# Weight matrices laid out by the host so that each partition's part of a slab is one run in memory

## The edit

The host stores w_in, w_mem_kv and w_out with one row for each partition, slab after slab, and in a slab the 16 blocks of that partition's rows side by side. The kernel reads a slab as one stretch of columns: a partition's part of a slab of 384 columns is now one run of 16 x 384 float32 where it was 16 runs of 384. The values, the tiles in SBUF, the instructions and their order stay.

```diff
-    din("normw", [128, 16]); ...; din("w_in", [D, DIN]); ...
+    din("normw", [128, 16]); ...; din("w_in", [128, 16 * DIN]); ...
-    din("w_mem_kv", [D, 1024]); din("w_out", [D, D]); ...
+    din("w_mem_kv", [128, 16 * 1024]); din("w_out", [128, 16 * D]); ...
-    wview = {"in": dr["w_in"].rearrange("(k p) c -> p k c", p=128), "kv": dr["w_mem_kv"].rearrange("(k p) c -> p k c", p=128)}
-    wout_v = dr["w_out"].rearrange("(k p) c -> p k c", p=128)
+    wview = {"in": dr["w_in"], "kv": dr["w_mem_kv"]}
...
-                pool.dma_start(out=W[slot][:, :, 0:n], in_=wview[src][:, :, c0:c0 + n]).then_inc(...)
+                pool.dma_start(out=W[slot][:, :, 0:n], in_=wview[src][:, 16 * c0:16 * (c0 + n)].rearrange("p (k c) -> p k c", k=16)).then_inc(...)
...
-            pool.dma_start(out=rw[:], in_=wview["in"][:, :, C_BR:C_BR + 16]).then_inc(S["w_r"], up("w_r", by=16))
+            pool.dma_start(out=rw[:], in_=wview["in"][:, 16 * C_BR:16 * (C_BR + 16)].rearrange("p (k c) -> p k c", k=16)).then_inc(S["w_r"], up("w_r", by=16))
...
-                pool.dma_start(out=wo[q][:], in_=wout_v[:, :, q * 512:(q + 1) * 512]).then_inc(...)
+                pool.dma_start(out=wo[q][:], in_=dr["w_out"][:, q * 8192:(q + 1) * 8192].rearrange("p (k c) -> p k c", k=16)).then_inc(...)
...
+    def slabs(src, cuts):
+        return np.ascontiguousarray(np.concatenate([src[:, a:b].reshape(16, 128, b - a).transpose(1, 0, 2).reshape(128, -1)
+                                                    for a, b in zip(cuts[:-1], cuts[1:])], axis=1))
...
-        "w_in": w, ...
+        "w_in": slabs(w, cuts_in), ...
```

More of the change, by code:

```diff
@@ L97, in program @@
     din("s0", [16, 384, 192]); din("ckT", [16, 512, 256]); din("cv", [16, 256, 512])
-    din("normw", [128, 16]); din("memw", [128, 16]); din("w_in", [D, DIN]); din("a_vnorm_w", [1, 768])
+    din("normw", [128, 16]); din("memw", [128, 16]); din("w_in", [128, 16 * DIN]); din("a_vnorm_w", [1, 768])
     din("wsT", [128, 4, 128]); din("wsTs", [128, 4, 128]); din("biasT", [128, 6, 128]); din("biasS", [128, 6, 128])
     din("bwa", [17, 384]); din("b_onorm_w", [1, 192])
-    din("w_mem_kv", [D, 1024]); din("w_out", [D, D]); din("final_norm_w", [1, D])
+    din("w_mem_kv", [128, 16 * 1024]); din("w_out", [128, 16 * D]); din("final_norm_w", [1, D])
     dout("yp", [1024, D]); dout("ys", [128, D]); dout("mkT", [512, 256]); dout("mv", [256, 512])
     dout("sp", [384, 192]); dout("ss", [16, 384, 192]); dout("cvs", [128, 768])
-    wview = {"in": dr["w_in"].rearrange("(k p) c -> p k c", p=128), "kv": dr["w_mem_kv"].rearrange("(k p) c -> p k c", p=128)}
-    wout_v = dr["w_out"].rearrange("(k p) c -> p k c", p=128)
+    wview = {"in": dr["w_in"], "kv": dr["w_mem_kv"]}
     TILES = [(dr["xpre"], t) for t in range(8)] + [(dr["xp"], t) for t in range(8)] + [(dr["xs"], 0)]
@@ L1259, in load @@
                     pool.wait_ge(S[before[0]], at(*before))
-                pool.dma_start(out=W[slot][:, :, 0:n], in_=wview[src][:, :, c0:c0 + n]).then_inc(S[f"w{slot}"], up(f"w{slot}", name, by=16))
+                pool.dma_start(out=W[slot][:, :, 0:n], in_=wview[src][:, 16 * c0:16 * (c0 + n)].rearrange("p (k c) -> p k c", k=16)).then_inc(S[f"w{slot}"], up(f"w{slot}", name, by=16))
             def rows(i):
@@ L1451, in load_out @@
             def load_out(q):
-                pool.dma_start(out=wo[q][:], in_=wout_v[:, :, q * 512:(q + 1) * 512]).then_inc(S[f"wo{q}"], up(f"wo{q}", by=16))
+                pool.dma_start(out=wo[q][:], in_=dr["w_out"][:, q * 8192:(q + 1) * 8192].rearrange("p (k c) -> p k c", k=16)).then_inc(S[f"wo{q}"], up(f"wo{q}", by=16))
             load_out(0)
@@ L1587 @@
         w[:, c0:c0 + 384] = w[:, c0:c0 + 384][:, KPERM]
+    def slabs(src, cuts):
+        return np.ascontiguousarray(np.concatenate([src[:, a:b].reshape(16, 128, b - a).transpose(1, 0, 2).reshape(128, -1)
+                                                    for a, b in zip(cuts[:-1], cuts[1:])], axis=1))
+    cuts_in = sorted({c0 for src, c0, *_ in SLABS.values() if src == "in"} | {C_BR, DIN})
+    cuts_kv = [0, 384, 768, 1024]
     a_s = f(a_ws).reshape(4, 128, 128)
@@ L1596 @@
         "normw": np.ascontiguousarray(f(norm_w).reshape(16, 128).T), "memw": np.ascontiguousarray(f(mem_norm_w).reshape(16, 128).T),
-        "w_in": w, "a_vnorm_w": f(a_vnorm_w).reshape(1, 768), "wsT": wsT, "wsTs": wsTs,
+        "w_in": slabs(w, cuts_in), "a_vnorm_w": f(a_vnorm_w).reshape(1, 768), "wsT": wsT, "wsTs": wsTs,
         "biasT": np.ascontiguousarray(a_b[heads]), "biasS": np.ascontiguousarray(np.tile(a_b[:, 0:8], (1, 16))[heads]),
@@ L1600 @@
         "b_onorm_w": f(b_onorm_w).reshape(1, 192),
-        "w_mem_kv": f(w_mem_kv).reshape(D, 1024), "w_out": f(w_out).reshape(D, D), "final_norm_w": f(final_norm_w).reshape(1, D),
+        "w_mem_kv": slabs(f(w_mem_kv).reshape(D, 1024), cuts_kv), "w_out": slabs(f(w_out).reshape(D, D), [0, 512, 1024, 1536, 2048]), "final_norm_w": f(final_norm_w).reshape(1, D),
     }
```

## The computation

```python
h = rmsnorm(x, norm_w)                       # x: (b, t, 2048)
proj = h @ w_in                              # w_in: (2048, 5648)
a_u, a_v, a_g, b_q, b_k, b_v, b_r, b_g, x_q, x_g = jnp.split(proj, split_points(), axis=-1)
a_o = spatial_gating(a_u, rmsnorm(a_v, a_vnorm_w), a_ws, a_bs)
log_a = jax.nn.log_sigmoid(b_r @ b_wa + b_ba) / 16.0
o_b, s_new = gla(b_q, b_k, b_v, log_a, s0)   # gated linear attention, state per head
m = rmsnorm(mem, mem_norm_w) @ w_mem_kv      # w_mem_kv: (2048, 1024)
mk, mv = jnp.split(m, 2, axis=-1)
o_x = memory_attention(x_q, mk, mv)
branches = jnp.concatenate([a_o * jax.nn.silu(a_g),
                            rmsnorm(o_b, b_onorm_w) * jax.nn.silu(b_g),
                            o_x * jax.nn.silu(x_g)], axis=-1)
y = rmsnorm(x + branches @ w_out, final_norm_w)   # w_out: (2048, 2048)
```

## Baseline

| what | value |
|---|---|
| time, median of 3 (lowest, highest) | 807.98 us (807.97, 808.71) |
| the profiled execution: time, span of its slowest core | 809.01 us, 807.9 us |
| spans of the 8 cores | 792.0 to 807.9 us |
| busy PE / PEld / DVE / ACT / POOL | 691.6 / 404.6 / 292.0 / 218.0 / 221.5 us |
| DMA packets | 81901, of them 4641 under 512 B and 75826 under 2 KB |
| DMA share, 0 to 20 us / 20 to 40 us | 0.94 / 0.84 |
| DMA share, 270 to 318 / 318 to 400 us | 0.95 / 0.91 |
| PE busy, 318 to 400 / 400 to 500 / 500 to 560 us | 75.87 of 82 / 76.33 of 100 / 44.00 of 60 us |

### One profiled run, no edit

One profiled execution on the slowest core, in us unless ns is written; L12 is line 12 of the kernel. 1 busy time (PEld: TensorE's weight loads), 2 busy tenths in 40 slices (PEclk: granted clock), 3 DMA queues, 4 the chain that ended last, 5 costly groups with the idle time before them and its releaser, 6 DMA issues.

```text
span 807.9 us, 12230 instructions; the slowest of 8 cores (792.0 to 807.9 us)
## 1 busy us (share of the span) xinstructions
PE 691.6 (86%) x4417; PEld 404.6 (50%) x4417; DVE 292.0 (36%) x513; ACT 218.0 (27%) x451; POOL 221.5 (27%) x290
## 2 busy tenths in 40 slices
PE   0567769799999999999976797695989999999995
PEld 0323246456766567555544464463656554444442
DVE  0543646674100203325241231342343455342434
ACT  3051644352012212110121323212962121101012
POOL 7141253211000203644534362533222110000001
PEclk9988859999999999999997898897999999999998
DMA  9843080795440598994977368779931961352522
GB/s 208 177 161 143 4 273 37 92 189 62 88 67 1 84 169 143 163 158 128 167 150 97 40 77 118 107 118 121 167 53 38 226 109 73 110 202 105 208 105 105
DMA packets 81901, 97.77 MB, mean 121 GB/s; under 512 B 4641, under 2 KB 75826, under 8 KB 77106
## 3 DMA queue, kind: packets, MB, share of 16 engines
q0 software_dynamic: 60272, 44.11, 41.0%
q1 hardware_dynamic: 21570, 52.87, 19.7%
HBM read 125.18 MB, written 15.89 MB: 175 GB/s over the span
## 4 chain that ended last, share of the span: by engine, by line
PE 64%; DMA 15%; ACT 7%; issue 5%; DVE 5%; POOL 4%; SPq 0%; DVEq 0%; ACTq 0%; POOLq 0%
PE P L313 22%; PE P L684 15%; PE P L319 12%; DMA ss<-S0f 8%; PE P L407 3%; DMA xf<-xpre 2%; PE P L341 2%; PE T L330 2%; DMA ck<-ckT 1%; DMA cv<-cv 1%; ACT junk L710 1%; POOL Sb L1393 1%; PE P L432 1%; ACT L754 1%; PE P L667 1%
## 5 line engine op out<-in xcount | busy, mean ns | idle before, releaser
L313 PE MATMUL P<-hT,W 128*128 128x384 bf16 x1536 | 271.2, 336 | 0.8 <-DVE branchT L1137 0.7
L313 PEld LDWEIGHTS P<-hT,W 128*128 128x128 bf16 x1536 | 154.0, 101 | 103.3 <-issue 14.8
L684 PE MATMUL P<-wo,branchT 128*128 128x512 bf16 x576 | 124.6, 379 | 0.0
L319 PE MATMUL P<-W,hT 128*128 128x384 bf16 x576 | 95.1, 326 | 0.0
L684 PEld LDWEIGHTS P<-wo,branchT 128*128 128x128 bf16 x576 | 56.3, 98 | 67.5
L319 PEld LDWEIGHTS P<-W,hT 128*128 128x128 bf16 x576 | 56.1, 98 | 36.3
L754 ACT ACTIVATE branchT<-P 128x384 bf16<-128x384 f32 x48 | 23.0, 491 | 123.9 <-PE P L313 123.8
L1223 DVE TENSOR_TENSOR ysl<-P,xres 128x512 f32<-128x512 f32 x36 | 24.9, 691 | 74.8 <-PE P L684 74.8
L330 PE MATMUL T<-ident,x_tok 128*128 128x128 bf16 x128 | 13.0, 274 | 33.8 <-POOL x_tok L1278 24.4
L914 ACT ACTIVATE xres<-ysl 128x2048 f32<-128x2048 f32 x8 | 15.3, 1910 | 95.3 <-DVE ysl L1223 95.3
L1265 POOL TENSOR_SCALAR nms<-nss 128x1 f32<-128x1 f32 x19 | 3.7, 194 | 129.0 <-ACT junk L710 80.8
(11 more groups left out here) (184 smaller groups left out, 851.7 us busy)
## 6 DMA issues: line engine op xcount, KB each, us to landing
W<-w_in POOLq DMA_DIRECT2D x14, 1536.0 KB, 17.4
xf<-xpre SPq DMA_DIRECT2D x8, 1024.0 KB, 9.5
xf<-xp SPq DMA_DIRECT2D x8, 1024.0 KB, 6.2
wo<-w_out POOLq DMA_DIRECT2D x4, 2048.0 KB, 31.2
xres<-xp SPq DMA_DIRECT2D x8, 1024.0 KB, 5.0
yp<-ysl SPq DMA_DIRECT2D x8, 1024.0 KB, 4.2
S0f<-s SPq DMA_DIRECT2D x16, 288.0 KB, 6.4
ss<-S0f SPq DMA_DIRECT2D x16, 288.0 KB, 4.3
```

What stands on the lines that cost most here:

```text
L313: ins = pe.matmul(P[b][0:m, 0:n], lhsT=w[:, k, c0:c0 + m], rhs=act_T[:, k, t0:t0 + n], start=(k == 0), stop=(k == 15))
L319: ins = pe.matmul(P[b][:, 0:n], lhsT=act_T[:, k, t0:t0 + 128], rhs=w[:, k, c0:c0 + n], start=(k == 0), stop=(k == 15))
L684: ins = pe.matmul(P[b][:, 0:512], lhsT=branchT[:, k, t * 128:(t + 1) * 128], rhs=wo[q][:, k, :], start=(k == 0), stop=(k == 15))
```

## Expected

Matmuls were taken to set the pace over most of the span, so only transfers sharing the DMA engines with slabs could gain: 4 + 2 + 1 = 7 us, giving 801 us, range 789 to 811 us.

## On the chip

Change in run time: +3.1%.

The changed kernel took 833.91 us (median of 4) against 808.35 us of the kernel before on the same chip: the ratio is 1.0311, with a 95% interval of 1.0286 to 1.0336. The forecast was 801 us, 789 to 811 us.

What follows compares the result with a forecast made beforehand.

Steps and rivals of the forecast that it cites:

- Step one: Weight slabs on GpSimd's queue: joined runs cut a fifth to a quarter off slab DMA time, nearly all off the gate columns.
- Step two: Start of the kernel: row tile 3 takes 11.61 us, later ones 6.2 us; 4 of these 5.4 us were taken as gain.
- Step three: Middle: PE's waits for cache tiles behind slabs, 9.2 us (ck) and 8.2 us (cv), shrink by 2 and 1 us.
- the sum: Gains added: 4 us at the start, 2 for ck, 1 for cv, 7 us in all; stores of states counted as nothing.
- The way to the other side: Whole-partition packets delay state stores and row tiles; four stores grow about 4 us each, start gains nothing: about 820 us.

## Looking back

### Why the prediction was wrong

The kernel became 3.1% slower (833.91 us, ratio 1.0311) where 801 us were forecast, because the joined slabs made other transfers wait that stand on the path. Read on all eight cores, the mean loss is 24.4 us up to the output projection: 8.2 us because the first row tiles land later, 13.7 us because a bias of the mixing lands 12.8 us later, and 2.5 us of idle time of PE in the long stretch between, 1.4 us of it behind a store of states that lands later.

**Main cause.** In the changed kernel nothing that SyncE issued while a slab of one run per partition was under way landed before that slab (the first to land, where there were several): none of 201 transfers on the eight cores. In the kernel before 149 of 247 landed ahead of it, and with the same layout read in short pieces 155 of 250. The bias, 384 KB, was issued 0.4 us after a quarter of the output weights and landed in 21.2 us, the slab in 21.5 us; before it took 7.8 us. In the mean of the cores it took 19.9 us behind a slab of one run per partition. With 16 unused floats behind each of a slab's 16 blocks, so that the same layout is read in short pieces, it took 8.4 us when it was issued behind the slab; with a gap behind every fourth block, and both issues ending together, 10.8 us. With gaps in all slabs and in the 16 gate columns the whole kernel took the time of before (ratio 1.0004, 0.9971 to 1.0037), so it is the length of the runs and not the place of the data. In the traces a slab that ran alone was 2048 packets of 768 written bytes before, each 79 ns long in the median, and is 128 packets of 12288 bytes, each 926 ns long. The Trainium skill, page "DMA: Bandwidth & Descriptors", section "Queues, rings and completion order", says that each engine takes turns between queues and drains a whole packet of several descriptors before it switches. By that rule longer descriptors make longer turns, and the traces agree (8.4, 10.8 and 19.9 us); no run here shows how many pieces make such a packet.

**Step one, slabs cost a fifth to a quarter less DMA time: right.** Median landing of a slab went from 17.4 to 14.0 us and the queue's share of the engines from 41.0% to 31.9%. The 16 gate columns, 64 KB ahead of the first slab, went from 21.9 to 11.1 us, not to almost nothing.

**Step two, row tile 3, the last of four that the first decay needs, comes 4 us sooner: this step failed, with its sign.** It was read as a tile that waits for too much DMA work, to be mended by less of it. It comes 8.3 us later in the mean of the cores (32.6 against 24.3 us). Each of two things is enough to make it late, and they do not add up. A slab of long pieces, once it runs, lets the tiles land only behind it: with long slabs and the gate columns as slow as before tile 3 came at 32.5 us. And the slow gate columns, 2048 pieces of 64 bytes ahead of the first slab k in one queue, had kept k out of the tiles' way for 20.8 us: with short slabs and the gate columns in one run tile 3 came at 28.5 us, with both in pieces at 25.7 us. Issuing k 1.5 us later, behind tile 2, changed nothing (33.5 us).

**Step three, 3 us from the cache tiles: nothing came.** PE's wait of 9.2 us for a key tile turned into one of 9.7 us for the queries; in the mean of the cores the two together went from 8.5 to 9.9 us. GpSimd copies the queries only when the last store of states has landed. That store, issued 2.2 us behind a slab, landed 3.9 us ahead of the slab in the mean of the cores before, and 1.6 us behind it now (9.3 and 11.2 us after its issue): the main cause again. The wait for the value tiles grew from 8.2 to 10.9 us in the profiled cores, from 8.1 to 9.3 us in the mean.

**What the sum did not have: the biases.** The late one landed in 7.8 us before and PE did not wait, so no row of PE's waits named it; VectorE's wait of 7.5 us did. At 21.2 us PE waited 13.4 us in the profiled core. In that wait the granted clock fell to 0.50 (1.2 GHz, from 646 to 654 us), and it was 1.00 (2.4 GHz) again from 660 to 664 us, with PE busy from 654 us on: the next 32 matmuls took 7.34 us where a later group of 32 took 5.20 us. The kernel before, without that idle time, had 1.00 from 630 to 645 us, over the same matmuls. Here order has a part too: a slab of 128 pieces is issued in 0.56 us and not 1.17 us, and so came ahead of the bias. With the long slab issued 1.3 us later against the bias, the bias landed in 7.1 us; with short pieces and the bias issued behind, in 8.4 us. It took both, long pieces and being ahead.

**The way to the other side named the right mechanism and priced it in the wrong place.** It had packets of a whole partition hold the engines, and let four stores of states grow by 4 us each, to 820 us. They grew little: the 16 stores together took 90.2 us before and 94.4 us now in the mean of the cores, the longest 11.4 and 13.4 us. In the profiled cores the longest had waited for most of its slab before as well (15.3 us beside a slab of 19.5 us) and waits for all of a shorter one now (14.7 us beside 14.2 us). The row tiles were named there too, but without a price, and the biases not at all. With the one place that was priced costing little and two that were not costing 8.2 and 13.7 us, the chance of 0.20 for slower was too low.

**Open.** Why the start was not mended by issuing k behind tile 2, while the loss at the bias was by issuing the slab behind it, is not shown. Between the decay gate and the biases PE stands idle 2 to 5 us longer in the kernels with long slabs than in those with short ones (49.1 to 49.4 us); beyond the wait for keys and queries it is spread over small waits that were not followed. PE's busy time there differs by up to 4.8 us between kernels (422.0 to 426.8 us in the means) without a cause that was tested.

### What to carry to other kernels

Joining the runs of a large transfer makes that transfer quicker and its neighbours in other queues later: before doing it, list what is issued within one slab's landing time of each slab, and which of these the path needs first. Let these be issued ahead of it, and see that they land ahead too (0.9 us was enough for the bias, 1.4 us was not for tile 2), or leave the slab in short pieces where it meets them. A slow transfer in a queue may be what holds a competitor back, so price what its successor will do when it is gone.

### What the runs showed of the hardware

- A transfer of 384 KB issued 0.4 us behind one of 2048 KB with long pieces, from another queue, landed with it (21.2 and 21.5 us); behind one with short pieces it took 8.4 us in the mean.
- Of the transfers that SyncE issued while a slab was under way, none of 201 landed ahead of a slab of one run per partition, and 149 of 247 ahead of one of short pieces, on the eight cores.
- The last store of states (288 KB), issued 2.2 us behind a slab, landed 3.9 us ahead of the slab in the kernel before and 1.6 us behind it in the changed one, in the mean of the cores. A tile of 1024 KB issued 0.9 us behind a quarter of the output weights took 33.0 us where it took 12.4 us, 0.6 us behind, with short pieces.
- GpSimd's issue of a slab of 384 columns took 0.56, 0.78 and 1.17 us for 128, 512 and 2048 pieces, enough to turn the order of two issues round.
- Reading the same short pieces from the layout by partition or from the rows of the matrix made no difference that shows (ratio 1.0004, 0.9971 to 1.0037).
